# One change to a decoder-layer kernel on 8 cores: where the sample states live, how many tile slots there are, and who reads the FFN weights

## The edit

- The sample states have no tile of their own: `Sx(half)` is an fp32 view of hT's last block (columns 2048 to 2559 in bf16), which is filled with transposed x only from t = 13 on. `evT` waits, for L = 0 and t >= 13, until the states of hp 1 are read by PE and stored.
- X4's two places become a third slot for x tiles 5 to 10 and for the third residual tile (`xslot`, `rslot`); `slotprev` gives the tile whose place is taken.
- SyncE's order is written out anew: x tiles 2 to 4 ahead of pvec, `load_x(7)` ahead of the g1, b1 loads, `load_S` and `store_S` split by hl_ (two DMAs each) and spread, `load_r(0)` to `load_r(2)` early.
- wb_d and wdb_d are gone, with `to_bf16` and `wd_bf16`. GpSimd's DMA queue reads fp32 slices of wgu and wd and casts them into SBUF; `load_f` moves from ACT's program to GpSimd's, at places of LOADAT; from load 34 on each is followed by two f of w_down (11 DMAs), ahead of GpSimd's last LayerNorm work.
- w_in's parts 0 to 2 are issued after `rstd` of tiles 2 to 4, and part 3 behind them, and no longer from the start.
- `samp_o` stands behind gates 2 and 3, `samp_kv(1,1)` in block 2, and `fin(1,11)` right behind `yl(3,1)` in block 3.

```diff
-    Sx = tile("Sx", [128, 2, 8, 128], F32, at=R0 + 8192)
+    def Sx(half):
+        return hTf[:, :, 1024 + 128 * half:1152 + 128 * half]
+    def xslot(t):
+        return (0, 1, 2, 3, 4)[t] if t < 5 else (0, 1, 4)[(t - 5) % 3] if t < 11 else (t - 11) % 2
+    def rslot(u):
+        i = UIX[u]
+        return i if i < 3 else (i - 3) % 2
     def rtile(u):
-        return Rr[:, q, :], q, P, col
+        return (Rr[:, 0, :], Rr[:, 1, :], X4[:, 1, :])[q], q, P, col
+    LOADAT = {(2, "start"): (0, 1), (2, "r0"): (2,), (2, "r1"): (3, 4, 5), (2, "x1"): (6,), (2, "hl"): (7, 8), (2, "y0"): (9, 10),
+              (2, "y1"): (11, 12), (2, "y2"): (13, 14), (2, "y3"): (15, 16),
+              (3, "start"): (17, 18), (3, "r0"): (19, 20), (3, "r1"): (21, 22), (3, "x1"): (23,), (3, "hl"): (24,),
+              (3, "y0"): (25, 26), (3, "y1"): (27, 28), (3, "y2"): (29, 30, 31), (3, "y3"): (32, 33)}
...
-        load_S(0)
+        load_x(t_of(1, 2))
         for k, t in enumerate((g1, b1)):
...
+        spill_h(5)
+        load_x(8)
+        w.wait_ge(*at("xls", 3))
+        e.dma_start(out=conv_s[:, :, 2, :], in_=xst[:, :, :]).then_inc(*land("st_cx", "cx"))
+        load_S(0, 0)
+        w.wait_ge(*at("vs"))
...
+        spill_h(6)
+        load_x(9)
+        load_S(0, 1)
+        w.wait_ge(*at("vs_d"))
+        load_vb(0, 0)
+        spill_h(7)
+        load_x(10)
+        load_r(0)
+        spill_h(8)
+        load_x(11)
+        load_r(1)
+        load_r(2)
+        load_vb(0, 1)
+        spill_h(9)
+        load_x(12)
+        store_S(0, 0)
+        spill_h(10)
+        store_S(0, 1)
+        spill_h1(0)
+        load_r(3)
+        load_vb(1, 0)
+        spill_h(11)
+        load_x(13)
+        load_S(1, 0)
+        spill_h1(1)
+        load_r(4)
+        load_S(1, 1)
+        spill_h(12)
+        load_x(14)
+        spill_h1(2)
+        load_vb(1, 1)
+        store_S(1, 0)
+        spill_h1(3)
+        load_r(5)
+        store_S(1, 1)
...
-        w.wait_ge(*at("wdb", 3))
-        for k in range(4):
-            w.wait_ge(*at("mm", "gu", 4 + 3 * k, 2, 1))
-            f0, f1 = (0, 6, 12, 17, NF)[k:k + 2]
-            e.dma_start(out=wd[:, f0:f1, :], in_=wdb_d[:, f0:f1, :]).then_inc(*land("ld_wd", "wd", k))
...
-        load_win(0)
         w.wait_ge(*at("gw0"))
         for t in range(5):
             rstd(0, t)
-            if t < 3:
-                load_win(1 + t)
+            if t >= 2:
+                load_win(t - 2)
+        load_win(3)
...
+        def load_f(*ls):
+            for l in ls:
+                f, x = LOADS[l][0][0], LBUF[l]
+                back = lprev(l)
+                if back is not None:
+                    w.wait_ge(*at("mm", "gu", *llast(back), 1))
+                elif x < 2:
+                    w.wait_ge(*at("sp", 0, 15 + x))
+                    w.wait_ge(*at("cast", 0, 15 + x))
+                else:
+                    w.wait_ge(*(at("sp", 0, 10) if x == 2 else at("sp", 1, 2)))
+                    w.wait_ge(*(at("cast", 0, 10) if x == 2 else at("cast", 1, 2)))
+                e.dma_start(out=wgu[:, x, :, :, :].rearrange("p g k c -> p (g k c)"), in_=wgu_in[f]).then_inc(
+                    *land("ld_f%d" % x, "wgu", l))
...
-            if n == 1:
-                samp_kv(0, 1)
+            if n in (1, 2):
+                samp_kv(n - 1, 1)
...
+        w.wait_ge(*at("mm", "wo", 15, 1))
+        w.wait_ge(*at("cast", 1, 15))
+        w.wait_ge(*at("sp", 1, 15))
+        w.wait_ge(*at("mm", "T", 1, 15))
+        for l in range(34, len(LOADS)):
+            load_f(l)
+            k = l - 34
+            if k < 11:
+                e.dma_start(out=wd[:, 2 * k:2 * k + 2, :], in_=wd_in[:, 2 * k:2 * k + 2, :]).then_inc(*land("ld_wd", "wd", k))
...
             w.wait_ge(*at("mm", "T", L, t))
+            if L == 0 and t >= 13:
+                w.wait_ge(*at("oS", 1))
+                w.wait_ge(*at("gs", 1, 1, 1))
...
             yl(n, 1)
+            if n == 3:
+                fin(1, 11)
             fill(n, "gg1")
```

More of the change, by code:

```diff
@@ L389, in sync_prog @@
             e.dma_start(out=t[:, :], in_=(lng, lnb)[k][0].partition_broadcast(128)).then_inc(*land("ld_g0", "gb0", k))
+        for t in (2, 3, 4):
+            load_x(t)
         e.dma_start(out=pvec[:], in_=pvec_in).then_inc(*land("ld_pv", "pvec"))
@@ L392, in sync_prog @@
         M.same(("pvec",), ("alw",))
-        for t in (2, 3, 4):
-            load_x(t)
         e.dma_start(out=sct[:], in_=scT_in).then_inc(*land("ld_sc", "sct"))
@@ L397, in sync_prog, with load_S @@
         e.dma_start(out=conv_s[:, :, 0:2, :], in_=scT_in[:, :, 1:3, :]).then_inc(*land("st_cv", "cv"))
-        def load_S(hp):
-            if hp == 0:
-                w.wait_ge(*at("sp", 0, 4))
-                w.wait_ge(*at("cast", 0, 4))
-            else:
+        def load_S(hp, hl_):
+            if hp == 1:
                 w.wait_ge(*at("gs", 0, 1, 1))
                 w.wait_ge(*at("oS", 0))
-            for hl_ in range(2):
-                for half in range(2):
-                    e.dma_start(out=Sx[64 * hl_:64 * hl_ + 64, half, :, :],
-                                in_=sg_in.rearrange("j h d v -> h d j v")[2 * hp + hl_, :, 8 * half:8 * half + 8, :]).then_inc(
-                                    *land("ld_S", "S", hp, hl_, half))
+            for half in range(2):
+                e.dma_start(out=Sx(half)[64 * hl_:64 * hl_ + 64],
+                            in_=sg_in.rearrange("j h d v -> h d j v")[2 * hp + hl_, :, 8 * half:8 * half + 8, :]).then_inc(
+                                *land("ld_S", "S", hp, hl_, half))
         def load_vb(hp, half):
@@ L491, in sync_prog @@
-        load_r(12)
-        spill_h1(11)
-        load_r(13)
+        spill_h(5)
[4 more added lines that the diff above has]
+        w.wait_ge(*at("vs"))
+        e.dma_start(out=vs_d.rearrange("h (j v) -> j h v", v=128),
+                    in_=vs.rearrange("j (h v) -> j h v", v=128)).then_inc(*land("st_vs", "vs_d"))
+        spill_h(6)
+        load_x(9)
+        load_S(0, 1)
@@ new lines, in sync_prog @@
+        spill_h(12)
[6 more added lines that the diff above has]
+        store_S(1, 1)
+        spill_h(13)
+        load_x(15)
+        spill_h(14)
+        load_x(16)
+        spill_h1(4)
+        load_r(6)
+        spill_h(15)
+        spill_h1(5)
+        load_r(7)
+        spill_h(16)
+        spill_h1(6)
+        load_r(16)
+        spill_h1(7)
+        load_r(8)
+        spill_h1(16)
+        load_r(9)
+        for u in range(8, 12):
+            spill_h1(u)
+            load_r(u + 2)
@@ L598, in pool_prog, with load_at @@
         e.dma_start(out=wo[:], in_=w_out).then_inc(*land("ld_wo", "wo"))
-        def wd_bf16(k):
-            f0, f1 = (0, 6, 12, 17, NF)[k:k + 2]
-            e.dma_start(out=wdb_d[:, f0:f1, :], in_=wd_in[:, f0:f1, :]).then_inc(*land("cv_d", "wdb", k))
-        def to_bf16(f0, f1, sem, key):
-            for f in range(f0, f1):
-                e.dma_start(out=wb_d[f], in_=wgu_in[f]).then_inc(*land(sem, key, f))
-            M.same((key,), (key, f1 - 1))
+        def load_f(*ls):
+            for l in ls:
+                f, x = LOADS[l][0][0], LBUF[l]
+                back = lprev(l)
+                if back is not None:
+                    w.wait_ge(*at("mm", "gu", *llast(back), 1))
[7 more added lines that the diff above has]
+                    *land("ld_f%d" % x, "wgu", l))
+        def load_at(n, where):
+            load_f(*LOADAT.get((n, where), ()))
         def ub(n, c):
@@ L667, in samp_kv @@
             w.wait_ge(*at("Se", hp, half))
-            e.tensor_tensor(out=Sx[:, half, :, :], in0=Sx[:, half, :, :], in1=vbx[:, :, :], op=ALU.add).then_inc(
+            e.tensor_tensor(out=Sx(half), in0=Sx(half), in1=vbx[:, :, :], op=ALU.add).then_inc(
                 *up("pool_done", "Sn", hp, half))
@@ L1327, in gelu @@
                 *up("act_done", "ev", "gg", n, c))
-        def load_f(l):
-            f, x = LOADS[l][0][0], LBUF[l]
-            back = lprev(l)
-            if back is not None:
-                w.wait_ge(*at("mm", "gu", *llast(back), 1))
-            elif x < 2:
-                w.wait_ge(*at("sp", 0, 15 + x))
-                w.wait_ge(*at("cast", 0, 15 + x))
-            else:
-                w.wait_ge(*at("oS", 1))
-                w.wait_ge(*at("gs", 1, 1, 1))
-            w.wait_ge(*at("wb%d" % (0 if f < 4 else 1 if f < 12 else 2)))
-            e.dma_start(out=wgu[:, x, :, :, :].rearrange("p g k c -> p (g k c)"), in_=wb_d[f]).then_inc(
-                *land("ld_f%d" % x, "wgu", l))
         def store_g(f, t):
```

170 lines of the change are left out of this document (44 added, 126 removed).

## What the kernel has to compute

```python
hp = layer_norm(concat([meta, x_prompt]), ln_in_g, ln_in_b)
p  = h @ w_in                     # 1024 -> 2576: x_lru | g_lru | q | k | v | g_gla | a_lr
u  = causal_conv4(x_lru)          # width 4, per channel
lru: r, i = sigmoid(blockdiag(u)); a = exp(-8 r softplus(-lam)); h_t = a h_{t-1} + sqrt(1-a^2) i u
y_lru = h * gelu(g_lru)
gla: S_t = exp(g_t) S_{t-1} + k_t v_t^T ; o_t = q_t S_t      # 4 heads, dk 64, dv 128, chunks of the sequence
y_gla = rmsnorm(o) * gn_g * silu(g_gla)
h = layer_norm(alpha * h + concat(y_lru, y_gla) @ w_out)      # ln1
h = layer_norm(alpha * h + (silu(h @ wg) * (h @ wu)) @ wd)    # ln2, D_FF = 2816
```

## The kernel as it stood

| | us |
|---|---|
| median of 3 runs | 1025.62 |
| lowest and highest run | 1021.14, 1031.11 |
| the profiled execution | 1026.5 |
| its span on the slowest core (core 3) | 1025.0 |
| spans of the other cores | 980.7 to 1024.9 |
| PE busy in the span | 820.6 (80%) |
| DVE, ACT, POOL busy | 525.1, 313.8, 254.3 |

### Profiler output for the unedited kernel

The page is one execution under the profiler, slowest core; times in us unless marked ns, Lnnn a source line. Parts: engine busy times, 40 slices in busy tenths (PEclk is TensorE's granted clock), DMA queues, the critical chain, the costliest instruction groups (busy, mean ns, idle before and its releaser), DMA issues.

```text
span 1025.0 us, 13148 instructions; the slowest of 8 cores (980.7 to 1025.0 us)
## 1 busy us (share of the span) xinstructions
PE 820.6 (80%) x4360; PEld 383.5 (37%) x4360; DVE 525.1 (51%) x776; ACT 313.8 (31%) x525; POOL 254.3 (25%) x310
## 2 busy tenths in 40 slices
PE   0575548863546997889996798799999999999995
PEld 0332213531212543334442244344444444444442
DVE  3696437582469466557642463562222223566555
ACT  1356224351215263255353126232111110111111
POOL 2433423451343022121112121010000001434434
PEclk9997669776669798899998799899999999999998
DMA  8899678556744343433139765238244205232211
GB/s 183 193 168 133 152 143 153 112 97 133 116 126 127 109 138 98 153 114 122 49 106 135 173 152 159 74 124 280 96 151 159 83 22 183 88 123 85 103 62 62
DMA packets 50897, 129.14 MB, mean 126 GB/s; under 512 B 7776, under 2 KB 25904, under 8 KB 48944
## 3 DMA queue, kind: packets, MB, share of 16 engines
q1 hardware_dynamic: 34064, 71.32, 22.1%
q0 software_dynamic: 3952, 24.87, 17.9%
q10 hardware_dynamic: 12816, 32.12, 10.0%
HBM read 120.62 MB, written 49.91 MB: 166 GB/s over the span
## 4 chain that ended last, share of the span: by engine, by line
PE 56%; DMA 16%; DVE 10%; issue 6%; ACT 5%; SPq 4%; POOL 1%; ACTq 0%; DVEq 0%; POOLq 0%
PE ps L945 26%; PE ps L1122 16%; PE ps L811 4%; PE ps L784 4%; DMA g_d<-s_gst 3%; PE ps L779 3%; DMA h_d<-s_X 3%; SPq L419 2%; DMA s_wgu<-wb_d 2%; DMA h_d<-s_Rr 2%; DMA s_X<-xp 2%; DMA s_Rr<-xp 2%; DMA s_vbx<-vs_d 1%; PE ps L931 1%; DVE s_bst L1535 1%
## 5 line engine op out<-in xcount | busy, mean ns | idle before, releaser
L945 PE MATMUL ps<-s_hT,s_wgu 128*128 128x512 bf16 (+1 forms) x1760 | 331.5, 345 | 31.9 <-DVE s_gst L1769 13.3
L945 PEld LDWEIGHTS ps<-s_hT,s_wgu 128*128 128x128 bf16 x1760 | 148.0, 99 | 206.6 <-issue 52.0
L1122 PE MATMUL ps<-s_wd,s_gT 128*128 128x512 bf16 (+1 forms) x748 | 161.8, 379 | 1.4 <-DVE s_gT L1769 1.4
L1359 ACT ACTIVATE s_stmp<-ps 128x512 f32<-128x512 f32 (+1 forms) x110 | 56.5, 514 | 202.0 <-PE ps L945 144.7
L779 PE MATMUL ps<-s_hT,s_win 128*128 128x512 bf16 (+3 forms) x488 | 105.1, 369 | 6.9 <-DVE s_qbd L1645 2.2
L1769 DVE TENSOR_TENSOR s_gT<-s_stmp,ps 128x512 bf16<-128x512 f32 (+1 forms) x73 | 38.8, 531 | 135.2 <-PE ps L945 118.9
L1122 PEld LDWEIGHTS ps<-s_wd,s_gT 128*128 128x128 bf16 (+1 forms) x748 | 72.6, 97 | 90.2 <-issue 2.4
L784 PE MATMUL ps<-s_win,s_hT 128*128 128x512 bf16 (+1 forms) x272 | 68.8, 409 | 17.6 <-DVE s_Rr L1553 15.6
L576 POOL TENSOR_SCALAR s_rs<-s_mv 128x1 f32<-128x1 f32 (+2 forms) x34 | 14.6, 429 | 227.9 <-DVE s_mv L1538 227.8
L811 PE MATMUL ps<-s_wo,s_hT 128*128 128x512 bf16 (+1 forms) x272 | 70.9, 420 | 0.1
L1769 DVE TENSOR_TENSOR s_gst<-s_stmp,ps 128x512 bf16<-128x512 f32 x37 | 25.4, 687 | 86.5 <-PE ps L945 46.8
(11 more groups left out here) (163 smaller groups left out, 1010.3 us busy)
## 6 DMA issues: line engine op xcount, KB each, us to landing
s_wgu<-wb_d ACTq DMA_DIRECT2D x52, 512.0 KB, 3.8
wb_d<-wgu POOLq DMA_DIRECT2D x22, 512.0 KB, 13.1
h_d<-s_Rr SPq DMA_DIRECT2D x18, 512.0 KB, 6.8
s_Rr<-h_d SPq DMA_DIRECT2D x16, 512.0 KB, 3.6
s_dres<-h_d SPq DMA_DIRECT2D x16, 512.0 KB, 3.7
y_p<-s_dres SPq DMA_DIRECT2D x32, 256.0 KB, 2.2
s_X<-xp SPq DMA_DIRECT2D x14, 512.0 KB, 5.3
h_d<-s_X SPq DMA_DIRECT2D x14, 512.0 KB, 5.8
```

The costliest lines, as they stand in the source:

```text
L945: m = e.matmul(ps[:, b, 0:N], lhsT=wgu[:, x, g, k, :], rhs=hT[:, k, c0:c0 + N], start=(k == 0), stop=(k == 7))
L1122: t = e.matmul(ps[0:P, b, :], lhsT=gT[:, f, c0:c0 + P], rhs=wd[:, f, 512 * half:512 * half + 512], start=(f == 0), stop=(f == NF - 1))
L1359: e.activation(out=stmp[:, 0:N], in_=ps[:, M.bank("gu", f, t, 0), 0:N], func=AF.Silu).then_inc(*up("act_done", "ev", "gu", f, t, 0))
```

## Forecast, written ahead of the run

Stalls ahead of 693 us, with no engine full in blocks 0 and 1, were the reducible part; PE is full afterwards. -8 - 20.7 - 33 - 4 - 18 - 6 + 3 = -86.7 from 1026.5 gave 940 us; range 940 - 30 to 985.

## Measured

The kernel now needs 8.0% less time.

The changed kernel takes 938.5 us (median of 4 runs, 936.6 to 941.6), the kernel before, beside it, 1023.4 us (1015.9 to 1031.1). The ratio is 0.920, with a 95% interval of 0.913 to 0.926: 85 us less by the medians and 82 by the ratio, where 940 us and 86.7 less were forecast. Some executions of a kernel take longer, most of them at a lower granted clock on some cores; the ratio and all times further on leave them out (here the 1031.1). The spans of the eight cores, which went from 980.7 to 1025.0 before, now lie between 927.1 and 939.7.

The account below looks back on a forecast made before the run.

Parts of the forecast that it names:

- -68 on the order: Share of the sum for the programs' new order, mostly x and residual waits going in blocks 0 (-20.7) and 1 (-39.0).
- rival 1: GpSimd's in-order program takes over the wait, with decay, 34 loads waiting for PE, rstd and ytk: 968 us; chance 0.17.
- Startup, -8: Before the first projection: three w_in parts no longer run beside the awaited x tile; -8 us (0 to -10).
- Block 1's new wait, +12: End of block 1: samp_decay(1) waits for load_S(1,1), now behind other transfers, holding rstd and ytk; +12 us (0 to +22).
- The vs_d wait: Block 0: it stays ahead of spill_h(6), but x tile 9 is wanted only in block 1, whose work hides it.
- samp_o, -6: Block 1: moved behind gates 2 and 3, its wait for Sn no longer holds up wout(0); -6 us (0 to -13).
- w_down's stall, -18: Block 3: with w_down's conversion gone, the stall from 545 to 590 us goes; -18 us (-12 to -23).
- Block 2, -4: Weight loads issued earlier by GpSimd: -8 us of PE's waits, +4 for GpSimd's in-order delays; ends -10 and +20.
- FFN, +3: Pure FFN stage: at 3.55 us per load, f5 comes 1 to 2 us late; +3 us, ends 0 and +37.
- Rivals 2 and 3: 2: FFN paced by 5.7 us loads, 974 us, chance 0.08; 3: fp32 loads land in turn, 1160 us, chance 0.04.
- Rival 4: Early stalls were cover: VectorE and hand-overs pace the block, only a third of 60 us returns; 980 us, chance 0.10.
- The rule: GpSimd's DMA descriptors can't be written during VectorE's two-port modes: 2.5 us later per weight load, some +20 in block 2.

Follow-up runs that it names:

- order_only: The changed kernel with the weights as before (GpSimd's conversions, ScalarE's bf16 loads, SyncE's w_down loads): 997.7 us, ratio 0.974.
- samp_o_back: The changed kernel with samp_o and ScalarE's oS back ahead of wout(p), behind gates 0 and 1, in blocks 1 and 2: 948.7 us, ratio 0.929.
- weights_only: The kernel before with only the weights changed: GpSimd's DMA reads fp32 weights straight into SBUF, no conversions: 962.4 us, ratio 0.939.
- fin_back: The changed kernel with VectorE's fin(1,11) back behind the last yl's and the final state: 943.1 us, ratio 0.924.
- state_ahead: The changed kernel with load_S(1,1) issued right behind load_S(1,0), ahead of spill_h1(1) and load_r(4): 937.0 us, ratio 0.914.
- wd_direct: The kernel before with only w_down's conversions gone, read in 11 fp32 loads beside the FFN stage: 998.7 us, ratio 0.977.
- wd_twice: The changed kernel with each of the 11 fp32 loads of w_down made twice, three loads apart: 950.3 us, ratio 0.930.
- conv_early: The changed kernel plus the 22 conversions of w_gate and w_up, into a DRAM copy that nothing reads: 971.6 us, ratio 0.950.
- both_ahead: The changed kernel with load_S(1,1) right behind load_S(1,0), and load_S(0,1), spill_h(6), load_x(9) ahead of block 0's vs wait: 933.4 us, ratio 0.9125.

## Looking back

### Why the prediction was right, and where it was not

**The total and the signs.** 940 forecast, 938.5 measured, inside the range; every stretch within 5 us of its line. Most of the signs came: no wait for s_Rr<-h_d, samp_decay(1) waiting 10.1 us, no piece of g_d<-s_gst in block 3, the FFN stage at 158.8 us and clock 1.00; blocks 0 and 1 are 5 and 2 us longer than named, and the weights land at the edge of the 5 to 7 us (median 7.0). But the early lines fit for reasons that are partly wrong, and that is luck: two terms, one far too large and one far too small, have nearly the right sum.

**The step that failed: block 0 and most of block 1.** The prediction says that in block 0 "load_S ... goes behind it, and the third x slot makes load_x(7) come before all that. Both x waits go", and in block 1 "r(0) to r(2) have a slot each and r(3) is issued before the state load". It put -68 on the order and -19 on the weights. Measured: the weights alone -62, the order alone -27, the order on top of the weights 24 (962 to 938). The failed step is the pricing: the whole of the early waits was booked on the order, and the removal of the conversions at nothing in blocks 0 and 1. The prediction had the cause in its first part (the issues are long "because the rings are loaded by GpSimd's conversions") and then priced their removal only for the stall in block 3. Its own, 89.5% of the 16 engines for one queue from 40 to 100 us, were read for the price of a load and not for what they mean to the others. And behind the waits that it took as gone it saw one late transfer of 12 us; order_only shows 54 us of GpSimd's waits on the state and vbx, 25 more than before. The wait moves to GpSimd there, as the name of rival 1 says, but for late DMAs and not for loads that wait for PE. A two-tile ring is enough for x when a spill lands in 3.8 us.

**What the order is worth without the conversions.** The 24 us are nearly all in three small moves. samp_o_back gives blocks 1 and 2 the lengths that they have in weights_only (120.7 and 163.1 us against 121.6 and 163.3), fin_back most of the difference in block 3 (201.7 against 203.8), and the start is 4 to 6 us earlier. Block 0 is no shorter than in weights_only. So the third slot, the state's new place and SyncE's new order in blocks 0 to 2, which the sum had made its largest terms, are left with some 1 us once the conversions are gone. That is a difference of stages and an estimate: no run takes these parts out alone.

**Startup, -8.** -6.9 came. The cause named, three w_in parts ahead of x, is at most one of two: undoing it puts the first projection at 35.95, some 1 to 3 us later.

**Block 1's new wait, +12.** GpSimd waits 10.1 us, "near 10" as written. Its worth to the block is 5 (state_ahead), as PE sees 6.6 us of it and other waits are as late.

**"The vs_d wait ... block 1's work hides it."** x tile 9 was never waited for, so this holds by its words. The chain of the profiled core ran through that piece, spill_h(6) and the state load behind it, but with both moved ahead of the wait block 0 ended at the same time (132.0 and 132.1).

**samp_o, -6.** 10 to 12 came: inside the bounds of 0 to -13, but the term was too small by nearly half, and the 4 us of it in block 2 were not foreseen.

**w_down's stall, -18.** In wd_direct the stage is 22.8 us shorter, at the bound of -23, and the kernel 24 (19 to 28 by the interval). The chain had one stall of 28.8 us to show; order_only's chain has two.

**Tail, -6.** 5.0 by fin_back. **Block 2, -4.** -6.5; weights_only has -1.8 (163.3), and samp_o's new place most of the rest. PE still waits 6.8 us in three pieces for weights there, the load at the block's middle among them; by core it is 0.4 to 10.7 us in the two profiles of the changed kernel, and was 6.2 to 12.1 before.

**FFN, +3.** -0.1. The price was 3.55 us per load and is 3.05 to 3.14; f 5 is not late. Rivals 2 and 3 needed 5.7 and 8.2 us per load, and both fall with wd_twice.

**Rival 4, early stalls as cover.** Blocks 0 and 1 gave 47 us of the 54 forecast; it falls.

**The clock, left out of the sum.** It did rise, in block 3 from 0.93 to 0.99 too, and PE's busy time there fell from 196.5 to 188.0 us at the same number of matmuls. In blocks 0 and 1, where up to 15 us were held possible, PE's busy time fell only from 160.6 to 157.9. As the total fits without it, the other terms were a little too large.

**The rule.** In block 2, where VectorE is busy 99.8 of 158.6 us, GpSimd issues its weight loads at this price (min, median and max in ns; then the times of the first and the last):

```profile
L620 POOL DMA_DIRECT2D s_wgu<-wgu x19: 527/547/667, 253.1 to 404.0; - x19
```

They land in 5.2 to 11.1 us, median 7.3. By the rule of the Trainium skill (SBUF — State Buffer, SBUF: two separate sides) each would be some 2.5 us later beside VectorE's two-port modes, an estimate from that page's figures. The issue times don't show it; whether the landing median, 7.3 where 5.6 was expected, holds some of it can't be told, as no run took VectorE's work away. In the FFN stage, where VectorE is busy only 33.3 of 158.8 us, the median is 7.3 too, but there w_down's loads share the queue.

**Still open:** the down projection's +3 us, which came in the changed kernel, weights_only and conv_early (175.9 to 177.8) and not in wd_direct (173.6) or order_only (172.9); no experiment was made on it. TensorE's busy time in that stage is the same in all of them (161 to 162 us). Nor was one made on why block 2 is shorter in both_ahead. And which property of the conversions makes the spills late (their bytes, their packets, or that they write DRAM) was not varied.

### What to carry to other kernels

When a queue of one part of a kernel fills the DMA engines, the waits of another part are its price: change the traffic first, on paper too, and price the order of the queues with landing times as they will be without it. A sum that fits stage by stage doesn't show its causes; two kernels with one half of the change each did. Where a wait is removed, look for what is late next under the same load, as the 54 us of order_only show.
